# Eight column pieces of an input projection multiplied in 2x2x2 blocks with seven half products

### What is the reference?

```python
def mixer(xn, w_in, conv_w, w_out, a_fwd, a_bwd, s_f0, s_b0, is_grid):
    Bsz, L, _ = xn.shape
    proj = xn @ w_in
    qk_w = RET_HEADS * RET_DK
    cuts = [CONV_W, 2 * CONV_W, 3 * CONV_W, 3 * CONV_W + qk_w, 3 * CONV_W + 2 * qk_w, 3 * CONV_W + 2 * qk_w + RET_W]
    gb, gc, h, q, k, v, g = jnp.split(proj, cuts, axis=-1)

    u = gc * h
    ...
    y_conv = gb * conv
    ...
    out = jnp.concatenate([y_conv, y_ret], axis=-1) @ w_out
    return out, s_f, s_b
```

### Which lines change?

Pieces 4 to 11 (h and gb) become four blocks of two pieces each. In a block the contraction (two halves of 512), the rows (two halves of 320) and the columns (two pieces of 128) are cut in two, and the four quarters of the result are made of seven products of half the contraction, half the rows and one piece (12 matmuls each) instead of eight (Strassen's algorithm in the form with shared sums). Four sums of quarters of the normed rows are made once by VectorE (128x1280 each) and split in high and low by ScalarE and VectorE. Four sums of weights (128x512) are made for each block by VectorE. The products' banks are added up by VectorE and, for the first product, copied by ScalarE; the quarters are then multiplied into u or the convolved u from SBUF. The high and low parts of weights are now made per product, 128x512. The small loads of GpSimd are all issued ahead of piece 3, the zeroing of the experts' output rows goes after the load of the sixth set of columns, and the weights of the expert set that has its own room (`extra`, where the early tables and weight sums now lie first) are loaded after the seventh.

```diff
+PLAIN_PIECES = 4
+SEVEN = 7
+BLOCKS = (CONV_PIECES - PLAIN_PIECES) // 2
+PRODUCTS = [(j, name) for j in range(BLOCKS) for name in ("p1", "p6", "p2", "p7", "p5", "p4", "p3")]
+PLACE = {product: n for n, product in enumerate(PRODUCTS)}
...
+        s_hi = {n: quarter(2560 * (n - 1)) for n in (1, 2, 3, 4)}
+        s_lo = {n: quarter(2560 * (n - 1) + HALF_K * HALF_TOK) for n in (1, 2, 3, 4)}
+        s_sum = [arena_d[:, HALF_K * HALF_TOK * n:HALF_K * HALF_TOK * (n + 1)].rearrange("p (k t) -> p k t", k=HALF_K) for n in range(2)]
+        t_room = [extra[:, early_w + SL * n:early_w + SL * n + SL] for n in range(5)] + [tail[2][:, 512:1024]]
...
+        def right_side(product):
+
+            j, name = product
+            of = {"p1": (1, 1), "p2": (2, 1), "p3": (2, 2)}
+            if name in of:
+                return weights_of(j, *of[name]), None
+            n = {"p4": 4, "p5": 1, "p6": 2, "p7": 3}[name]
+            return weight_sum(j, n), n
...
+        def block_bank(j, name):
+
+            return bank[PLACE[j, name] % 8][:, 0:HALF_TOK]
...
-                if n == ADA_FIRST + 2:
+                if n == ADA_FIRST + 5:
...
-                if n == ADA_FIRST + 3:
+                if n == ADA_FIRST + 6:
+
+                    sp.wait_ge(w_lo_ready, 3 + PLAIN_PIECES + SEVEN * BLOCKS)
+                    sp.wait_ge(dec_done, 1)
...
+            pool.dma_start(tail[1][:, 0:1024], a["c_rope"]).then_inc(small_in, 16)
+            for tap in range(3):
+                pool.dma_start(conv_w[:, tap, :], a["conv_w"][0, tap].rearrange("(m p) -> p m", p=P),
+                               allow_slow_non_contiguous=True).then_inc(small_in, 16)
+            pool.dma_start(w_router[:, :, 0:GROUPS],
+                           a["w_router_group"][0].rearrange("(p k) n -> p k n", k=KT)).then_inc(small_in, 16)
+            pool.dma_start(w_router[:, :, GROUPS:],
+                           a["w_router_expert"][0].rearrange("(p k) n -> p k n", k=KT)).then_inc(small_in, 16)
+            pool.dma_start(b_router[:, 0:GROUPS], a["b_router_group"].partition_broadcast(P)).then_inc(small_in, 16)
+            pool.dma_start(b_router[:, GROUPS:], a["b_router_expert"].partition_broadcast(P)).then_inc(small_in, 16)
+
+            def low_piece(p_):
+                pool.wait_ge(w_hi_ready, made(p_))
+                w = wide(ADA_FIRST + p_ // 4)
+                pool.tensor_tensor(as_piece(w_lo[p_ % 2], p_), piece_of(w, p_), as_piece(w_hi[p_ % 2], p_),
+                                   ALU.subtract).then_inc(w_lo_ready, 1)
+
+            low_piece(3)
+            for o, product in enumerate(PRODUCTS):
+                pool.wait_ge(w_hi_ready, 3 + PLAIN_PIECES + o + 1)
+                pool.tensor_tensor(block_part(w_lo, o), right_side(product)[0], block_part(w_hi, o), ALU.subtract).then_inc(w_lo_ready, 1)
+            for p_ in range(CONV_PIECES, PIECES):
+                low_piece(p_)
...
+            def high_sum(turn):
+
+                n = (1, 2, 4, 3)[turn]
+                act.wait_ge(sums_ready, turn + 1)
+                act.activation(s_hi[n], s_sum[turn % 2], ACT.Copy).then_inc(xn_hi_ready, 1)
+
+            def high_product(o):
+
+                act.wait_ge(proj_mm, (2, 3, 4, 4)[o] if o < 4 else PLAIN_PIECES + o - 3)
+                product = PRODUCTS[o]
+                w, n = right_side(product)
+                if n is not None:
+                    act.wait_ge(sums_ready, sum_done(product[0], n))
+                elif o in (0, PLACE[2, "p1"]):
+                    landed(act, ADA_FIRST + 1 + product[0] // 2)
+                act.activation(block_part(w_hi, o), w, ACT.Copy).then_inc(w_hi_ready, 1)
...
+            high_sum(0)
+            high_part(3)
+            conv_c_out(0)
+            high_sum(1)
+            conv_c_out(1)
+            act.wait_ge(decay_in, 16 * 3)
+            act.activation(decay[:, 1, :], decay[:, 0, :], ACT.Exp).then_inc(dec_el, 1)
+            high_sum(2)
+            high_sum(3)
+            conv_c_out(2)
+            high_product(0)
+            high_product(1)
+            for o in range(2, SEVEN * BLOCKS):
+                if o == 3:
+                    conv_c_out(3)
+                high_product(o)
+                j, name = PRODUCTS[o - 3] if o >= 3 else (0, "")
+                if name == "p1":
+
+                    act.wait_ge(proj_mm, PLAIN_PIECES + PLACE[j, "p1"] + 1)
+                    if j >= 2:
+                        act.wait_ge(block_read, reads_done(j - 1, "p6"))
+                    act.activation(c11[j % 2], block_bank(j, "p1"), ACT.Copy).then_inc(conv_c_ev, 1)
...
+            left_side = {"p1": normed(1, 1), "p2": normed(1, 2), "p4": normed(2, 2), "p3": [s_hi[4], s_lo[4]],
+                         "p5": [s_hi[1], s_lo[1]], "p6": [s_hi[2], s_lo[2]], "p7": [s_hi[3], s_lo[3]]}
+            for o, (j, name) in enumerate(PRODUCTS):
+                pe.wait_ge(w_lo_ready, 3 + PLAIN_PIECES + o + 1)
...
+                elif o >= 8:
+                    before = PRODUCTS[o - 8]
+                    if before[1] == "p1":
+                        pe.wait_ge(conv_c_ev, CB + before[0] + 1)
+                    else:
+                        pe.wait_ge(block_read, reads_done(*before))
+                if j == 0 and name in ("p6", "p5", "p7", "p3"):
+                    pe.wait_ge(xn_lo_ready, KT + {"p5": 1, "p6": 2, "p3": 3, "p7": 4}[name])
+                rights = [block_part(b, o) for b in (w_hi, w_lo)]
+                for c in range(HALF_K):
+                    last = split_product(block_bank(j, name), [b[:, c, :] for b in rights], [b[:, c, :] for b in left_side[name]],
+                                         c == 0, c == HALF_K - 1)
                 last.then_inc(proj_mm, 1)
...
+                    if piece == CONV_PIECES and t == 0:
+                        pe.wait_ge(conv_c_ev, CB + BLOCKS)
+                        pe.wait_ge(block_read, reads_done(BLOCKS - 1, "p2"))
+                    elif piece == CONV_PIECES and t == NT - 1:
+                        pe.wait_ge(block_read, reads_done(BLOCKS - 1, "p7"))
+                    elif piece == CONV_PIECES + 4 and t == 0:
+                        pe.wait_ge(block_read, reads_done(BLOCKS - 1, "p3"))
...
+            def low_sum(turn):
+
+                n = (1, 2, 4, 3)[turn]
+                dve.wait_ge(xn_hi_ready, KT + turn + 1)
+                tt(s_lo[n], s_sum[turn % 2], s_hi[n], ALU.subtract).then_inc(xn_lo_ready, 1)
+
+            dve.wait_ge(xn_dve, KT)
+            dve.wait_ge(xn_act, KT)
+            tt(s_sum[0], xnT[:, low_k, second], xnT[:, high_k, second], ALU.add).then_inc(sums_ready, 1)
+            dve.wait_ge(sums_ready, 1)
+            tt(s_sum[1], s_sum[0], xnT[:, low_k, first], ALU.subtract).then_inc(sums_ready, 1)
+            low_sum(0)
+            dve.wait_ge(sums_ready, 2)
+            dve.wait_ge(xn_lo_ready, KT + 1)
+            tt(s_sum[0], xnT[:, high_k, first], s_sum[1], ALU.subtract).then_inc(sums_ready, 1)
+            low_sum(1)
+            dve.wait_ge(xn_lo_ready, KT + 2)
+            tt(s_sum[1], xnT[:, low_k, first], xnT[:, low_k, second], ALU.subtract).then_inc(sums_ready, 1)
+            low_sum(2)
+            low_sum(3)
+
+            def weight_sums(j):
+
+                if j % 2 == 0:
+                    landed(dve, ADA_FIRST + 1 + j // 2)
+                if j >= 2:
+                    dve.wait_ge(w_lo_ready, 3 + PLAIN_PIECES + PLACE[j - 2, "p4"] + 1)
+                t1, t2, t3, t4 = (weight_sum(j, n) for n in (1, 2, 3, 4))
+                tt(t1, weights_of(j, 1, 2), weights_of(j, 1, 1), ALU.subtract).then_inc(sums_ready, 1)
+                dve.wait_ge(sums_ready, sum_done(j, 1))
+                tt(t3, weights_of(j, 2, 2), weights_of(j, 1, 2), ALU.subtract).then_inc(sums_ready, 1)
+                tt(t2, weights_of(j, 2, 2), t1, ALU.subtract).then_inc(sums_ready, 1)
+                dve.wait_ge(sums_ready, sum_done(j, 2))
+                tt(t4, weights_of(j, 2, 1), t2, ALU.subtract).then_inc(sums_ready, 1)
+
+            weight_sums(0)
...
+            def add(out, a, j, name, last=True):
+
+                product_done(j, name)
+                ins = tt(out[j % 2], a[j % 2], block_bank(j, name), ALU.add)
+                if last:
+                    ins.then_inc(block_read, 1)
+                    dve.wait_ge(block_read, reads_done(j, name))
+                else:
+                    then(ins)
+
+            def first_sums(j):
+
+                dve.wait_ge(conv_c_ev, CB + j + 1)
+                add(c12, c11, j, "p6")
+                add(c11, c11, j, "p2")
+
+            def second_sums(j):
+
+                add(c21, c12, j, "p7")
+                add(c22, c21, j, "p5", last=False)
+                add(c12, c12, j, "p5")
+
+            def last_sums(j):
+
+                add(c21, c21, j, "p4")
+                add(c12, c12, j, "p3")
+
+            def quarters_out(j):
+
+                dst, m, b = (u, yconvT)[j // 2], 2 * (j % 2), j % 2
```

(126 more changed lines are left out.)

19 lines of the change are left out of this document (6 added, 13 removed).

### Where does the old version spend its time?

The page is one execution under the profiler, slowest core; times in us unless marked ns, Lnnn a source line. Parts: engine busy times, 40 slices in busy tenths (PEclk is TensorE's granted clock), DMA queues, the critical chain, the costliest instruction groups (busy, mean ns, idle before and its releaser), DMA issues.

```text
span 654.1 us, 9020 instructions
## 1 busy us (share of the span) xinstructions
PE 596.0 (91%) x3679; PEld 424.6 (65%) x3679; DVE 324.0 (50%) x650; ACT 154.0 (24%) x298; POOL 154.6 (24%) x125
## 2 busy tenths in 40 slices
PE   3699999999999999999999799999999887978875
PEld 3579999988888876744688696555555444444421
DVE  1443117826070235746976864455456755334347
ACT  5235522113222223336221111101101000100123
POOL 0041652343342300012720011222212211111200
PEclk9989999999999999999999879999999999899999
DMA  7989950303213049987962989999999999999984
GB/s 268 386 318 369 361 166 1 129 0 129 85 45 129 0 158 375 379 303 252 369 194 97 362 319 381 416 420 416 420 417 416 421 418 416 421 419 417 406 339 186
DMA packets 53453, 188.42 MB, mean 288 GB/s; under 512 B 6001, under 2 KB 6185, under 8 KB 42273
## 3 DMA queue, kind: packets, MB, share of 16 engines
q1 hardware_dynamic: 45176, 166.33, 65.6%
q0 software_dynamic: 7264, 18.86, 7.8%
q10 hardware_dynamic: 968, 2.63, 1.1%
HBM read 172.28 MB, written 21.79 MB: 297 GB/s over the span
## 4 chain that ended last, share of the span: by engine, by line
PE 65%; DMA 18%; DVE 6%; SPq 5%; issue 2%; ACT 2%; POOL 1%; DVEq 0%; POOLq 0%; ACTq 0%
DMA ring<-in_w_up_e 12%; PE bank L1227 11%; PE bank L1228 11%; PE bank L1229 11%; PE bank L1581 8%; PE bank L1601 4%; PE bank L1186 3%; SPq L564 2%; PE bank L1443 2%; PE bank L1526 2%; DMA x<-in_x_sample 2%; PE bank L1573 1%; SPq L570 1%; DMA arena_cd<-expert_in_rows,idx 1%; PE bank L1463 1%
## 5 line engine op out<-in xcount | busy, mean ns | idle before, releaser
L1581 PE MATMUL bank<-ring,arena_ab 128*64 128x256 f32 x336 | 79.8, 392 | 11.6 <-DMA ring<-in_w_up_e 11.1
L753 POOL TENSOR_TENSOR w_lo<-ring,w_hi 128x1024 fp32r<-128x1024 f32 x25 | 61.3, 2453 | 107.7 <-ACT w_hi L940 107.6
L1585 PE MATMUL bank<-ring,arena_ab 128*64 128x256 f32 x336 | 79.8, 392 | 0.0
L1581 PEld LDWEIGHTS bank<-ring,arena_ab 128*64 128x64 f32 x336 | 46.6, 141 | 46.1 <-DMA ring<-in_w_up_e 17.5
L1751 DVE TENSOR_TENSOR arena_ab<-arena_ab,bank 64x256 f32<-64x256 f32 x32 | 19.4, 607 | 105.3 <-ACT arena_ab L1123 105.3
L1227 PE MATMUL bank<-arena_ab_r,w_hi 128*128 128x320 f32 x192 | 62.0, 323 | 4.1 <-DVE xn_lo L1751 2.9
L1227 PE MATMUL bank<-w_hi,arena_ab_r 128*128 128x512 f32 x160 | 63.3, 396 | 0.0
L861 POOL DMA_INDIRECT expert_out_rows<-arena_ab,row_out x31 | 31.5, 1017 | 133.3 <-DVE arena_ab L1751 127.5
L1228 PE MATMUL bank<-w_lo,arena_ab_r 128*128 128x512 f32 x160 | 62.9, 393 | 0.0
L1229 PE MATMUL bank<-w_hi,xn_lo 128*128 128x512 f32 x160 | 62.8, 392 | 0.0
L1228 PE MATMUL bank<-xn_lo,w_hi 128*128 128x320 f32 x192 | 59.8, 311 | 0.0
(11 more groups left out here) (319 smaller groups left out, 1105.0 us busy)
## 6 DMA issues: line engine op xcount, KB each, us to landing
ring<-in_w_ada SPq DMA_DIRECT2D x11, 2048.0 KB, 12.6
ring<-in_w_down_e SPq DMA_DIRECT2D x21, 1024.0 KB, 24.1
ring<-in_w_gate_e SPq DMA_DIRECT2D x21, 1024.0 KB, 21.1
ring<-in_w_up_e SPq DMA_DIRECT2D x21, 1024.0 KB, 24.0
ring<-in_w_in SPq DMA_DIRECT2D x6, 2048.0 KB, 8.8
arena_ab<-in_w_down_e SPq DMA_DIRECT2D x15, 512.0 KB, 24.6
expert_out_rows<-ring SPq DMA_DIRECT2D x1, 5120.0 KB, 22.0
x<-in_w_gate_e SPq DMA_DIRECT2D x5, 1024.0 KB, 26.1
```

The lines of the kernel that those rows point to most:

```text
L753: pool.tensor_tensor(as_piece(w_lo[p_ % 2], p_), piece_of(w, p_), as_piece(w_hi[p_ % 2], p_), ALU.subtract).then_inc(w_lo_ready, 1)
L1581: pe.matmul(bank[2 + p_][0:BLK, 0:DE], lhs, w_gate(s)[:, kt, :], start=(kt == 0), stop=(kt == KT - 1))
L1585: last = pe.matmul(bank[2 + p_][BLK:2 * BLK, 0:DE], lhs, up_rows(s, kt), start=(kt == 0), stop=(kt == KT - 1))
```

### How long did it take before?

| | |
|---|---|
| profiled execution | 655.93 us, span 654.1 us |
| TensorE (PE) busy | 596.0 us, 91%, 3679 matmuls |
| VectorE (DVE) busy | 324.0 us, 50% |
| ScalarE (ACT) busy | 154.0 us, 24% |
| GpSimd (POOL) busy | 154.6 us, 24% |
| chain that ended last | PE 65%, DMA 18%, DVE 6% |
| the three lines of the split product in that chain (L1227, L1228, L1229) | 11% each |

### What did the forecast say?

The prediction took TensorE as the bound where the change acts: 8.1 us saved (matmuls 7.0, a wait 1.1) less 4.7 us given back made -3.4 us, so 655.6 us, with a range of 650.5 to 663.

### Faster or slower?

Run time went up by 1.0%.

The changed kernel takes 665.65 us (median of 4 runs, 664.75 to 666.79) against 659.08 us of the kernel before: a ratio of 1.0103 with a 95% interval of 1.0082 to 1.0124, slower by 6.6 us. The profiled execution took 665.04 us.

The account below looks back on a forecast made before the run.

Parts of the forecast that it names:

- 7.0 us of matmuls: In the h and gb pieces, 28 products replace eight pieces, taking 48 matmuls or 7.0 us off TensorE's path.
- 1.1 us of a wait: TensorE's wait for a remainder goes, as GpSimd's slow issue of small loads no longer stands between two pieces: 1.1 us.
- VectorE's waits for GpSimd: In each block, VectorE's operations on two SBUF operands wait while GpSimd subtracts: an estimated 5 us per block.
- 2.2 us at the second product: Given back at the second product, whose weight sum follows VectorE's eight operations on the rows: 2.2 us.
- 2 us at the change to q: Given back after the blocks, where the q pieces need the last block's banks: 2 us.
- 0.5 us between: Given back between the second product and the change to the q pieces: 0.5 us.
- which the eight banks mostly absorb: In the blocks, VectorE trails by its waits, and the eight PSUM banks were to absorb most of that lag.
- 11 + 5 = 16 us of work and waits per block: VectorE's some 11 us of sums, additions and products plus 5 us of waits per block, against TensorE's 12.3 us.
- The counter-case named in the prediction: Remainders and VectorE's sums shut each other out: blocks take 16 instead of 12.3 us, about 668 us; chance of slower 0.24.
- The later zeroing and loads: The moved loads fall where DMA is idle and were to cost nothing.

### Why was the prediction wrong?

655.6 us was forecast, within 650.5 to 663; 665.65 us came, outside the range and on the other side of the kernel before. Two steps failed, one by its size and one by its absence.

**What the matmuls save was right.** Forecast were 7.0 us of matmuls and 1.1 us of a wait, 8.1 in all. With GpSimd's remainders cut to a quarter of their columns, the first tile of q came at 146.79 us, although this kernel starts later: ScalarE's third high part, which waits for TensorE, came at 48.23 us instead of 46.20 in the kernel before, which evicts that tile at 151.23. So the stage was 151.23 + 2.03 - 146.79 = 6.5 us shorter, with 1.7 us of TensorE's waits left in it: together 8.2.

**What the blocks give back was mis-sized.** The prediction had VectorE's waits for GpSimd at 5 us per block, let the eight PSUM banks absorb most of them, and gave back 2.2 us at the second product, 2 us at the change to q and 0.5 us between: 4.7 us. Measured in the changed kernel were 1.9 us at the second product, 2.8 us at the change to q and 3.4 us between, most of it one wait of 2.5 us in the last block: 8.1 us. So the first two terms came about, and the one that was mis-sized is the 0.5 us between; the step that failed is "which the eight banks mostly absorb". Two further executions of the same blocks, in kernels that differ from the changed one only in TensorE's other code, had 0.8 us between and 5.4 and 5.5 us in all, but also a lowered clock behind such waits, for which the sum had no term; by its mean in those stretches it cost some 1.8 and 3.5 us, an estimate. So 7 to 9 us were given back in all three, which is about what the products save. By the prediction's own figures VectorE had 11 + 5 = 16 us of work and waits per block against TensorE's 12.3, and measured were 17.3 and 17.1 us from one block's weight sums to the next. The banks let TensorE run ahead of VectorE's additions (0.7 us of waits for one inside the blocks), but VectorE also makes the weight sums that TensorE's later products are fed with, in the same order of work; a lag there goes into the next products by way of ScalarE and GpSimd, and GpSimd stood idle for 6.18 us before 115.02 us for that reason, just ahead of the wait of 2.5 us. VectorE was busy for 63.1 of 65 us.

The cause of these durations is GpSimd: four products from SBUF took 5.54 us while it subtracted and 1.70 us while it was idle, a weight sum 1.66 and 0.69 us. With its subtractions cut to a quarter, VectorE was busy for 52.9 instead of 63.2 us with the same work, TensorE's idle time between 65 and 130 us fell from 4.5 to 1.2 us, and 8.2 us went from the stage, some 3.5 of them clock. That run also signals each remainder sooner. With remainders as short and GpSimd kept busy the gain did not come, but there GpSimd itself was late (63% of the chain), so that run does not part the two. In the changed kernel the chain from 65 to 129.85 us has only VectorE and issue times in it, and no remainder. The Trainium skill, in "SBUF — State Buffer", section "SBUF: two separate sides", says that a VectorE operation with two SBUF inputs and a GpSimd operation that reads SBUF lock each other out for the whole instruction. The trace agrees, with these numbers. The counter-case named in the prediction, blocks of 16 us for this very reason, had the mechanism, but its 668 us is more than the blocks cost; that 665.65 us came near it is luck, as some 5 us of the loss have another cause.

**The end of the kernel was not in the sum at all.** This is the larger part of the loss. The change shortens TensorE's code, by which the branch behind the experts and its target moved by 76 instructions. The branch lasted 6.20 us instead of 0.36, the final sums behind it started after 5.42 us of idle time instead of 1.77, and TensorE's clock was 0.50 to 0.59 for the next 7 us. With some 195 instructions that never run taken out behind the branch, the changed kernel took 659.2 us, and its ratio to the kernel before fell from 1.0103 to 1.003 (1.0 to 1.006), some 5 us. The kernel before, with 160 instructions that never run put in there, rose to 661.29 us (ratio 1.0047, 1.0015 to 1.008). In all eight kernels the time from the last expert's second product to the end goes with the place of the branch and its target. In five the branch lasts 0.36 to 0.47 us and that time is 31.1 to 32.3 us, the kernel before and the one with the nearer target among them. In three they are 3.85 to 6.20 and 36.7 to 38.7 us: the changed kernel, the kernel before with its branch moved on by 180 instructions, and the kernel before with the target moved away.

That the wait is the fetch of code is inferred, as the profile names no releaser; in these three a packet of the instruction queue starts 2.3 to 2.4 us before the branch ends. By the Trainium skill's "Runtime: NRT & Kernel Launch", section "Instruction fetch mechanics", code comes in blocks of 256 instructions, the next of which is fetched while one runs. The traces agree in their instruction packets of 16 KB, and all eight kernels fit the rule if the branch stands at most 75 instructions into its block in the kernel before: then its target lies in the next block in the five and one further in the three. Where the blocks begin no run shows. Why the idle time is 5.2 to 5.4 us in two of the three and 3.1 us in the third, where the packet starts sooner, stays open.

**So the outcome is two things.** Of the 6.6 us some 5 come from the place of TensorE's code at the end. Without them the seven products still gain nothing: the ratio is 1.003 (1.0 to 1.006), from no change to a loss of 4 us, since VectorE, held up by GpSimd, gives back the 8.1 us. The later zeroing and loads show no cost of their own: TensorE is busy for all of 130 to 160 us while they run, as before.

### What carries over to other kernels?

When work is taken from the bounding engine and given to two others, don't add up their durations engine by engine: where VectorE's operations on two SBUF operands meet GpSimd's, read a duration from a row in which the other engine was busy, and ask what else that engine feeds. Here the banks took up most of a lag in what consumes results, but not one in what makes the next operands. And a change of an engine's instruction count can move time in a stage that it doesn't touch: look at the first operations behind a taken branch, and test such a gain or loss by adding or cutting code there that never runs.

### What was not expected of the hardware?

A wait of 3.1 to 5.4 us without a releaser stood behind a taken branch or not, by the number of instructions ahead of it and within it alone; the branch's own record showed it, with 3.85 to 6.20 us instead of 0.36 to 0.47. The granted clock fell to its lower level (0.50 of full speed, 1.2 GHz) there: the twelve matmuls of the final sums took 4.54 to 5.49 us instead of 2.85. Instructions that only wait on a fulfilled semaphore are not free either: 76 of them at TensorE's start moved its first matmul from 10.65 to 13.62 us, and 180 from 10.75 to 24.83 us. The 104 more cost 11.2 us, some 0.11 us each, an estimate from these two runs.
